# Who adds the squares of the second norm, and when: a decoder layer on one core

**Profile.** How to read it: one execution, slowest core, us unless ns; L and a number is a source line. 1 busy time by engine, 2 the same in 40 slices (tenths; PEclk the granted TensorE clock), 3 DMA queues, 4 the chain that set the end, 5 groups by cost and what they waited for, 6 DMA issues and landing times.

```text
span 1077.4 us, 16142 instructions
## 1 busy us (share of the span) xinstructions
PE 1070.7 (99%) x6322; PEld 883.4 (82%) x6322; DVE 667.7 (62%) x822; ACT 508.0 (47%) x807; POOL 367.6 (34%) x329
## 2 busy tenths in 40 slices
PE   9999999999999999999999999999999999999998
PEld 9998877777878787878888888888888878888886
DVE  7305589679698957996433424333333688778776
ACT  8414457666567535463333333333333554544531
POOL 0301143100000007205545453544545744525462
PEclk9999999999999999999999999999999999999999
DMA  8101100110114043114323232331332775454433
GB/s 293 40 1 42 57 20 21 40 42 21 40 58 159 31 134 132 40 59 142 132 59 127 108 119 68 127 127 44 141 110 87 267 301 180 126 172 148 135 100 156
DMA packets 37530, 113.26 MB, mean 105 GB/s; under 512 B 4944, under 2 KB 9808, under 8 KB 36048
## 3 DMA queue, kind: packets, MB, share of 16 engines
q1 hardware_dynamic: 37168, 111.90, 30.2%
q10 hardware_dynamic: 288, 0.33, 0.1%
HBM read 83.64 MB, written 28.57 MB: 104 GB/s over the span
## 4 chain that ended last, share of the span: by engine, by line
PE 93%; DVE 3%; issue 2%; ACT 1%; POOL 0%; DVEq 0%; ACTq 0%; POOLq 0%
PE ps L1382 28%; PE ps L1384 28%; PE ps L1383 28%; PE ps L1620 1%; PE ps L1593 1%; DVE h L1822 1%; PE ps L1577 1%; PE ps L1640 1%; PE ps L1635 1%; PE ps L1637 1%; PE ps L1646 1%; PE ps L1563 1%; PE ps L1433 0%; DVE olo L1827 0%; PE ps L1565 0%
## 5 line engine op out<-in xcount | busy, mean ns | idle before, releaser
L1777 DVE TENSOR_TENSOR glo<-graw,ghi 128x1024 fp32r<-128x1024 f32 x21 | 26.2, 1247 | 138.6 <-POOL s34raw L716 138.3
L1382 PE MATMUL ps<-uhi,whi 128*128 128x512 f32 x272 | 111.5, 410 | 0.0
L1384 PE MATMUL ps<-uhi,wlo 128*128 128x512 f32 x272 | 106.2, 390 | 0.0
L1383 PE MATMUL ps<-ulo,whi 128*128 128x512 f32 x272 | 106.1, 390 | 0.0
L2170 DVE TENSOR_TENSOR yacc<-ps,yacc 128x512 f32<-128x512 f32 x104 | 68.7, 685 | 9.9 <-PE ps L1384 9.9
L1382 PE MATMUL ps<-ubhi,arhi 128*128 128x512 f32 x176 | 68.9, 391 | 0.1
L1383 PE MATMUL ps<-ublo,arhi 128*128 128x512 f32 x176 | 68.5, 389 | 0.0
L1384 PE MATMUL ps<-ubhi,arlo 128*128 128x512 f32 x176 | 68.5, 389 | 0.0
L1382 PE MATMUL ps<-ohi,s34hi 128*128 128x512 f32 x168 | 65.4, 389 | 0.8 <-ACT ps L1207 0.8
L1382 PE MATMUL ps<-ohi,s12hi 128*128 128x512 f32 x168 | 65.6, 390 | 0.1
L1384 PE MATMUL ps<-ohi,s12lo 128*128 128x512 f32 x168 | 65.4, 389 | 0.0
(11 more groups left out here) (345 smaller groups left out, 2907.2 us busy)
## 6 DMA issues: line engine op xcount, KB each, us to landing
hidden<-hst SPq DMA_DIRECT2D x11, 1792.0 KB, 6.0
ubraw<-hidden SPq DMA_DIRECT2D x33, 512.0 KB, 5.4
graw<-wg SPq DMA_DIRECT2D x22, 512.0 KB, 4.4
uraw<-wu SPq DMA_DIRECT2D x21, 512.0 KB, 3.5
wraw<-wproj SPq DMA_DIRECT2D x17, 512.0 KB, 3.5
araw<-wd SPq DMA_DIRECT2D x22, 384.0 KB, 4.8
h<-xT SPq DMA_DIRECT2D x8, 512.0 KB, 5.0
h_kept<-h SPq DMA_DIRECT2D x16, 256.0 KB, 2.2
```

Of the source, the lines that this page charges most:

```text
L1382: nc.tensor.matmul(out, whi_, xhi_, start=first, stop=False, skip_group_check=seeded)
L1383: nc.tensor.matmul(out, whi_, xlo_, start=False, stop=False, skip_group_check=seeded)
L1384: return nc.tensor.matmul(out, wlo_, xhi_, start=False, stop=last, skip_group_check=seeded)
L1777: nc.vector.tensor_tensor(glo[g % 2][:, :], graw[g % 2][:, :], ghi[g % 2][:, :].bitcast(F32), ALU.subtract).then_inc(s_glo, 1)
```

**Timings so far.**

| what | value |
|---|---|
| time, median of 3 runs | 1081.63 us (1079.83 to 1081.78) |
| profiled execution: its time, its span | 1079.24 us, 1077.4 us |
| PE busy | 1070.7 us, 99% of the span, 6322 matmuls |
| DVE busy | 667.7 us, 62% |
| ACT busy | 508.0 us, 47% |
| POOL busy | 367.6 us, 34% |
| granted clock of TensorE, mean | 1.000 |

**Task.**

```python
h = h + mixed @ w_out[l]            # mixed: recurrent heads and window attention, side by side
u = rms_norm(h, norm2_gain[l])      # the second norm: mean of the squares over the 1024 channels
h = h + (jax.nn.silu(u @ w_ffn_gate[l]) * (u @ w_ffn_up[l])) @ w_ffn_down[l]   # D_FF = 2816
```

**Modification.** POOL adds only four of the eight squares of half 0 and seven of half 1, and DVE adds the others (new step `NB`). For half 0 the weight sums of group 1 on POOL (`XS`) come behind its squares, not ahead. The product with the ones stands after the first part of group 25 for half 0 and after two tiles of group 0 for half 1; before, it stood after the first part of group 27 and after four tiles. The steps that scale and split the tiles, and the high and low parts of the gate weights of groups 1 and 2, move ahead. `t3` becomes two tiles at other addresses, and product 6 of group 1 comes ahead of product 1 of group 2.

```diff
--- before.py
+++ after.py
@@ -208,13 +208,14 @@
     order += oc(3) + [("NS", 0)] + part(17, 1) + oc(4) + part(18, 0) + [("WL", N_PROJ + 6)] + oc(5) + [("NM", 0), ("NL", 0)]
     order += part(18, 1) + oc(6) + part(19, 0) + oc(7) + [("NS", 1)] + part(19, 1) + [("NX", 0), ("NH", 0)]
     order += [("W", N_PROJ + 7)] + part(20, 0) + [("NY", 0)] + part(20, 1) + [("NM", 1), ("NL", 1), ("WL", N_PROJ + 7)]
-    order += [("W", N_PROJ + 8)] + o(21) + part(22, 0) + [("NX", 1), ("NH", 1), ("XG", 1), ("XU", 1), ("XS", 1)]
+    order += [("W", N_PROJ + 8)] + o(21) + part(22, 0) + [("NX", 1), ("NH", 1), ("XG", 1), ("XU", 1)]
     order += [("WL", N_PROJ + 8)] + part(22, 1) + [("NY", 1)] + o(23) + [("XH", 0)]
-    order += o(*range(32, 40)) + [("NA", 0), ("XL", 0)] + o(24) + [("XL", 1)] + o(25, 26) + part(27, 0) + [("SS", 0)]
-    order += part(27, 1) + [("NT", 0), ("NT", 1), ("OL", 0)] + part(28, 0) + [("NT", 2), ("OL", 1)] + part(28, 1)
-    order += part(29, 0) + [("NT", 3), ("OL", 2)] + part(29, 1) + [("OL", 3)] + o(30) + [("NT", 4)] + o(31) + [("NA", 1)]
-    order += [("NT", 5), ("OL", 4), ("NT", 6), ("OL", 5), ("NT", 7), ("OL", 6), ("OL", 7), ("C", "gate")]
-    order += [("FG", 0, k) for k in range(4)] + [("SS", 1)] + [("FG", 0, k) for k in range(4, KT)]
+    order += o(*range(32, 40)) + [("NA", 0), ("NB", 0), ("XS", 1), ("NA", 1)] + o(24) + part(25, 0) + [("SS", 0)]
+    order += part(25, 1) + [("XL", 0), ("NT", 0), ("NT", 1)] + o(26) + [("OL", 0), ("NT", 2)] + o(27)
+    order += [("OL", 1), ("NT", 3), ("XL", 1)] + o(28) + [("OL", 2), ("NT", 4), ("OL", 3)] + o(29)
+    order += [("GH", 1), ("NT", 5)] + part(30, 0) + [("GL", 1)] + part(30, 1) + [("GH", 2), ("NT", 6), ("NT", 7)] + o(31)
+    order += [("GL", 2), ("NB", 1), ("OL", 4), ("OL", 5)] + [("FG", 0, k) for k in range(2)] + [("SS", 1)]
+    order += [("OL", 6), ("OL", 7)] + [("FG", 0, k) for k in range(2, KT)]
     res = []
     for step in order:
         res.append(step)
@@ -351,7 +352,7 @@
         b12hi, b12lo = at("b12hi", 135, [P, 4, HALF], F32R), at("b12lo", 127, [P, 4, HALF], F32R)
         t1 = at("t1", 79, [P, 4, HALF])
         t2 = at("t2", 23, [P, 4, HALF])
-        t3 = at("t3", 39, [P, 4, HALF])
+        t3 = [at(f"t3{c}", kb, [P, 2, HALF]) for c, kb in enumerate((171, 43))]
         nsq = [[at(f"nsq{x}{m}", kb, [P, HALF]) for m, kb in enumerate(kbs)]
                for x, kbs in enumerate(((71, 73, 75, 77, 79, 81, 83, 85), (55, 57, 59, 61, 87, 89, 147, 149)))]
         nrs = at("nrs", 203, [P, 2, HALF])
@@ -417,7 +418,8 @@
         s_sq, s_acc, s_ss, s_ln, s_rs = (sem("n1_square"), sem("n1_added"), sem("n1_sum"), sem("n1_ln"),
                                          sem("n1_rstd"))
         s_uhi, s_ulo = sem("u_hi"), sem("u_lo")
-        s_rt, s_rtok = sem("rstd_t"), sem("rstd_by_token")
+        s_rt, s_rtok = sem("rstd_t"), sem("rstd_by_token_or_n2_last_sums")
+        s_nfin, NFIN0 = s_rtok, 2
         s_vmm, s_vev = sem("value_group"), sem("value_evac")
         s_pmm, s_pev, s_ufree = sem("proj_group"), sem("proj_evac"), sem("u_tiles_free")
         s_blk, s_ash, s_asl = sem("blk_ready"), sem("an_sq_hi"), sem("an_sq_lo")
@@ -471,7 +473,7 @@
 
         order = schedule()
         N_CONST = 6
-        NSUM = (((0, 1), (2, 3), (0, 2), (4, 5), (6, 7), (4, 6), (0, 4)), tuple((0, m) for m in range(1, KT)))
+        NSUM = (((0, 1), (2, 3), (0, 2)), tuple((0, m) for m in range(1, KT - 1)))
 
         def unit_used(u):
 
@@ -502,7 +504,7 @@
         STAGES = FT // 2 + 1
         N = 2 * STAGES
 
-        products = [(1, 1), (2, 1), (5, 1), (1, 2), (6, 1), (3, 1), (7, 1)]
+        products = [(1, 1), (2, 1), (5, 1), (6, 1), (1, 2), (3, 1), (7, 1)]
         for g in range(2, GROUPS):
             products += [(1, g), (4, g - 1), (5, g), (6, g), (2, g), (3, g), (7, g)] if g > 2 else \
                 [(2, 2), (5, 2), (6, 2), (4, 1), (3, 2), (7, 2)]
@@ -808,7 +810,7 @@
                     for i, (m, m2) in enumerate(NSUM[x]):
                         pool.wait_ge(s_nsq, 8 * x + m2 + 1)
                         if i and (m2 - m > 1 or m == 0):
-                            pool.wait_ge(s_nacc, 7 * x + i)
+                            pool.wait_ge(s_nacc, 3 * x + i)
                         nc.gpsimd.tensor_tensor(nsq[x][m][:, :], nsq[x][m][:, :], nsq[x][m2][:, :], ALU.add)\
                             .then_inc(s_nacc, 1)
 
@@ -1181,8 +1183,8 @@
                     act.wait_ge(s_un, i + 1)
                     act.wait_ge(s_omm, o_no[39 if i < 4 else 31] + 1)
                     nc.scalar.activation(uhi_k[TILES[i]][:, :], h[:, 0, TILES[i], :], ACT.Copy).then_inc(s_ohi, 1)
-                elif kind == "C":
-                    gate_hi(1)
+                elif kind == "GH":
+                    gate_hi(step[1])
 
             def b12_hi(k):
                 act.wait_ge(s_un, KT + k + 1)
@@ -1287,7 +1289,6 @@
                     act.wait_ge(s_nss, 2)
                 operand_hi(2, k, k + 1, h[:, 1, 4 + k, :])
             seed_b(1)
-            gate_hi(2)
             silu_1(0)
             for c in range(2):
                 act.wait_ge(s_t1, c + 1)
@@ -1298,12 +1299,12 @@
             for c in range(2):
                 act.wait_ge(s_t2, c + 1)
                 operand_hi(5, 2 * c, 2 * c + 2, t2[:, 2 * c:2 * c + 2, :])
-            keep_p5(1)
             for c in range(2):
                 act.wait_ge(s_t3, c + 1)
                 if c == 0:
                     act.wait_ge(s_first, 4)
-                operand_hi(6, 2 * c, 2 * c + 2, t3[:, 2 * c:2 * c + 2, :])
+                operand_hi(6, 2 * c, 2 * c + 2, t3[c][:, :, :])
+            keep_p5(1)
             seed_c(1)
             for c in range(2):
                 act.wait_ge(s_t4, c + 1)
@@ -1406,7 +1407,7 @@
             def norm_sum(x):
                 if x == 0:
                     pe.wait_ge(s_st, NH * NC)
-                pe.wait_ge(s_nacc, 7 * (x + 1))
+                pe.wait_ge(s_nfin, NFIN0 + 4 + x)
                 nc.tensor.matmul(ps[:, 4 + x, :], ones[:, :], nsq[x][0][:, :], start=True, stop=True).then_inc(s_nss, 1)
 
             def first_group(half, k):
@@ -2089,8 +2090,23 @@
                     dve.wait_ge(s_ohi, i + 1)
                     nc.vector.tensor_tensor(ulo_k[TILES[i]][:, :], h[:, 0, TILES[i], :],
                                             uhi_k[TILES[i]][:, :].bitcast(F32), ALU.subtract).then_inc(s_olo, 1)
-                elif kind == "C":
-                    gate_lo(1)
+                elif kind == "GL":
+                    gate_lo(step[1])
+                elif kind == "NB" and step[1] == 0:
+                    a = nsq[0]
+                    for i, m in enumerate((4, 6)):
+                        dve.wait_ge(s_nsq, m + 2)
+                        nc.vector.tensor_tensor(a[m][:, :], a[m][:, :], a[m + 1][:, :], ALU.add).then_inc(s_nfin, 1)
+                    dve.wait_ge(s_nfin, NFIN0 + 2)
+                    nc.vector.tensor_tensor(a[4][:, :], a[4][:, :], a[6][:, :], ALU.add).then_inc(s_nfin, 1)
+                    dve.wait_ge(s_nfin, NFIN0 + 3)
+                    dve.wait_ge(s_nacc, 3)
+                    nc.vector.tensor_tensor(a[0][:, :], a[0][:, :], a[4][:, :], ALU.add).then_inc(s_nfin, 1)
+                elif kind == "NB":
+                    a = nsq[1]
+                    dve.wait_ge(s_nsq, 2 * KT)
+                    dve.wait_ge(s_nacc, 3 + 6)
+                    nc.vector.tensor_tensor(a[0][:, :], a[0][:, :], a[7][:, :], ALU.add).then_inc(s_nfin, 1)
                 elif kind == "XL":
                     i = step[1]
                     lo, raw, hi = ((g0lo, g0raw, g0hi), (u0lo, u0raw, u0hi))[i]
@@ -2192,24 +2208,23 @@
                 dve.wait_ge(s_un, KT + 2 * c + 2)
                 dve.wait_ge(s_nss, 2)
                 nc.vector.tensor_tensor(t1[:, kk, :], h[:, 1, kk, :], h[:, 0, kk, :], ALU.subtract).then_inc(s_t1, 1)
-            gate_lo(2)
             for c in range(2):
                 operand_lo(4, 2 * c, 2 * c + 2, t1[:, 2 * c:2 * c + 2, :], 13 + c)
             for c in range(2):
                 kk = slice(2 * c, 2 * c + 2)
                 dve.wait_ge(s_un, 12 + 2 * c + 2)
-                if c == 0:
+                if c == 1:
                     dve.wait_ge(s_first, 4)
-                nc.vector.tensor_tensor(t3[:, kk, :], h[:, 1, 4 + 2 * c:6 + 2 * c, :], h[:, 1, kk, :], ALU.subtract)\
+                nc.vector.tensor_tensor(t3[c][:, :, :], h[:, 1, 4 + 2 * c:6 + 2 * c, :], h[:, 1, kk, :], ALU.subtract)\
                     .then_inc(s_t3, 1)
                 dve.wait_ge(s_t3, c + 1)
                 dve.wait_ge(s_b12lo, 4)
-                nc.vector.tensor_tensor(t2[:, kk, :], t3[:, kk, :], h[:, 0, kk, :], ALU.add).then_inc(s_t2, 1)
+                nc.vector.tensor_tensor(t2[:, kk, :], t3[c][:, :, :], h[:, 0, kk, :], ALU.add).then_inc(s_t2, 1)
             for c in range(2):
                 operand_lo(5, 2 * c, 2 * c + 2, t2[:, 2 * c:2 * c + 2, :], 15 + c)
             s34_lo(1)
             for c in range(2):
```

(2 more changed lines are left out.)

**Predicted.** PE was taken as the bound. A 2 us new wait less 1.2 us removed gave 0.8 us slower if additions collide, 1.2 faster if not; weighed, half a microsecond slower: 1082.1 us, range 1079.7 to 1084.2.

**Effect.** Run time went up by 1.1%.

| what | before | after |
|---|---|---|
| time, median | 1080.84 us (4 runs) | 1093.67 us (1092.07 to 1093.82, 4 runs) |
| ratio of after to before | | 1.0114, 95% interval 1.0102 to 1.0126 |
| profiled execution: its time, its span | 1079.24 us, 1077.4 us | 1093.58 us, 1091.7 us |
| PE busy | 1070.7 us, 6322 matmuls | 1074.9 us, 6322 matmuls |
| granted clock of TensorE, mean | 1.000 | 0.994 |

A forecast was written before the change was run, and what follows sets the result against it.

The forecast's parts named there:

- PE bounds the kernel and its matmuls do not change; only waits can move: Whole kernel: PE is busy 1070.7 of 1077.4 us, no matmul is added or removed, so only its waits can change.
- The first product with the ones waits about 2 us: Half 0, after group 24: DVE's four additions beside POOL take 1.36 us each, end near 421.3; PE, there at 419.1, waits.
- VectorE gets the norm of half 1 some 3 us earlier: Half 1: DVE has the norm about 3 us sooner, which covers the low parts for the earlier product 6.
- The two old waits go: PE's 0.84 us for ACT's copy at product 3 of group 1 and 0.35 us for POOL's last sum vanish, together 1.2 us.
- The banks of groups 28 to 30 as the slow side: Slow case: DVE's fuller queue could hold the banks of groups 28 to 30 for another 2 us.
- the 1.2 us hoped for: Gain from the two removed PE waits, if DVE's additions and POOL's work don't collide.

**Why the prediction was wrong.**

The forecast was 1082.1 us, within 1079.7 to 1084.2, with a change within 0.2% as the likeliest case; 1093.67 us were measured, 1.1% above before.

**Main cause.** TensorE (PE) asks for the two sums of squares earlier than VectorE can deliver them, 3.2 us too early for half 0 and 6.4 us for half 1, and TensorE's clock falls to 1.2 GHz behind each wait. In the trace the two waits make 9.2 us more than before and the half-rate matmuls about 4.6, together 13.8 us, of which 1.7 come back later. With the steps of this stretch put back in their old places the kernel took 1085.73 us, 7.9 us less, and with the old product order too 1082.87 us. (Differences between medians of runs, here and below, can be off by about 1 us: the kernel before itself took 1080.04 to 1081.29 us beside them.)

**PE bounds the kernel and its matmuls do not change; only waits can move: right, but short of one term.** The matmuls did not change in number, but their rate did. PE was busy for 1074.9 us instead of 1070.7. The granted clock was 0.50 from 451 to 454 us behind the wait of 6.4 us, and 0.51 from 424 to 427 behind the wait of 3.2 us. This term, 4.6 us, was not in the sum at all. The page "TensorE: Matmul & The Clock Gate" of the Trainium skill, section "What's actually happening", says that a clock gate lowers the pulses that reach the array by how busy PE was just before. The trace agrees: the low level came behind idle stretches only, and a wait of 0.2 us in the same place left the clock at 1.00.

**The first product with the ones waits about 2 us: right in mechanism, too small.** VectorE's four additions of squares of half 0, beside POOL's work, were priced at 1.36 us each; they took 1.55 to 1.65, the chain ended at 422.2 and not 421.3, and PE waited 3.2 us. With POOL held back until they were done, they took 0.69 us (the first two 2.0 together, since POOL was still at its own squares), the wait was 0.2 us, and the kernel took 1089.73 us, 3.9 less. The page "GPSIMD Engine Reference" of the Trainium skill, section "Key points", names this: POOL shares its SBUF interfaces with VectorE and gets in the way of its instructions with two SBUF inputs. The trace agrees on both sides of that rule. The additions to h, with one input from PSUM, took 0.68 us while POOL was at work (at 422.17), and the additions of squares, with both inputs in SBUF, 1.6.

**VectorE gets the norm of half 1 some 3 us earlier: this is the step that failed.** The prediction priced a wait at the first sum only, and put the wait at the second at nothing. VectorE got the norm 8.6 us later instead: it began to scale half 1 at 457.2 us, against 448.6 before. The second sum was ready 8.7 us later: VectorE's last addition of squares ended at 451.9 us, where POOL had ended its last one at 443.2 before the change. Some 4.4 us of this are the first wait and its slow matmuls, by which the last group of the projection ended later; the rest is VectorE's queue. VectorE takes its instructions in order. The change put the scaling of three more tiles and the low part of a gate weight ahead of the last addition to h, and one more low part ahead of the sum. The low parts of two more weights, 1.2 us each, had been made just ahead of the additions of groups 24 and 25 before, and came behind the first sum now. No wait of PE came of this work where it stood before, and here PE waited for what came behind it. The runs take the 6.4 us apart (the three effects overlap and do not add up):
- With the product with the ones back behind four tiles, PE waited 4.2 us. So 2.2 us were its place on PE, and 4.2 the lateness of VectorE. The time was 3.8 us less.
- With the gate weights' parts taken out of the way, the wait was 5.1 us and the time 3.0 us less. The sum came only 1.2 us earlier, as two scalings then ran beside POOL's additions and took 3.05 us instead of 1.40, and the sum stood 0.69 us for ScalarE's last square.
- With the same steps in another order, so that VectorE had work of its own while ScalarE squared a tile and made a copy, the wait was 4.0 us and the time 3.5 us less (2.3 by the ratios to the kernel before). In the changed kernel VectorE stood 1.22 us three times and 0.99 us once for ScalarE in this stretch.

**The two old waits go: right, and worth little.** The prediction put the wait for ScalarE's copy at 0.84 us; that is how long ScalarE stood idle before the copy, and PE stood 0.76 us, so that the two waits are 1.1 us and not 1.2. Both are gone from the list, though a longer one stands in place of the 0.35 us at the first sum, and PE won back 1.7 us around products 6 and 3 with the smaller gaps there. But this gain is there because PE came 14 us late and VectorE had run ahead. Product 6 began near 482.8 us, and its first low part was ready at 481.3. With the steps in their old places, where PE comes hardly late, the same product order made PE wait 3.5 us for that low part, and the kernel took 1085.73 us against 1082.87 with the old order.

**The banks of groups 28 to 30 as the slow side: wrong place.** VectorE's fuller queue was named as a danger, for another 2 us at these banks. No matmul of these groups waited for a bank. The lateness of VectorE behind PE gathered instead, unseen on PE: 6.2 us at group 31, against 1.7 us before the change, and came due all at once at the sum of half 1.

**What stays open.** No run removed both waits with the new places of the steps, so whether that schedule can win the 1.2 us hoped for isn't known. The two tiles of t3 were never run alone; the run that keeps them, the split of the additions and the later place of POOL's weight sums took 1.0018 times the time before (1.0006 to 1.0030), and which of the three costs that is not settled. In its trace PE waits 1.0 us at the second sum, where VectorE first stands 0.88 us for POOL's last addition and then takes 0.69 us for its own. The time from the last matmul to the end, 3.6 us before and 5.3 after, is not explained either.

**What to carry to other kernels.**

When a step is moved ahead on the engine that bounds the kernel, list what its helper engine must have done by then, in the order of that engine's queue, and for every sum or handover that moves, not for the first alone. Filler work put ahead of a helper's last step can make the bounding engine wait as soon as it asks for that step, and each of the ten waits of 3.1 to 8.6 us on TensorE in these profiles cost another 1.5 to 3 us in slow matmuls. What a removal or a saving brings is read at the next handover, and not from the length of the work removed: with POOL held back at the first sum, 4.1 us won there left 1.9 at the second, since POOL's weight sums then slowed VectorE's next work; with some 3 us of gate weights' low parts taken out, the sum came 1.2 us earlier.

**What the runs showed of the hardware.**

- A wait of PE of 3.2 us was followed by a half-rate stretch to 427.0 us in one profile and to 425.8 in another, after the same wait in the same place (3.2 us; the ones start at 422.4 and 422.1). It cost about 1.6 us in both, since in the second the lower rate also began earlier. Behind the wait of 6.4 us it lasted to 457.6. The waits of 0.2 to 1.0 us in this stretch left the clock at full speed.
- POOL and DVE slow each other: POOL's addition of 512 columns took 1.29 us alone and 1.60 to 1.76 beside the additions of squares, and DVE's 0.69 and 1.6.
- The scaling of a tile, which reads two tiles in SBUF, took 0.74 us alone and up to 1.78 us; its longest ones fell beside POOL's additions of squares.
